# RG-LRU's scan dealt to a later slot of the inverse, and the last norm's weights loaded to another place

### What does this kernel compute?

```python
def rglru(xb, gb, conv_w, conv_b, wa, ba, wx, bx, lam):
    conv = causal_conv(xb, conv_w) + conv_b
    gate_r, gate_i = sigmoid(conv @ wa + ba), sigmoid(conv @ wx + bx)
    log_a = -LRU_C * gate_r * jax.nn.softplus(-lam)
    a = jnp.exp(log_a)
    inp = jnp.sqrt(-jnp.expm1(2.0 * log_a)) * (gate_i * conv)
    h = scan(a, inp)              # h_t = a_t h_(t-1) + inp_t
    return h * jax.nn.gelu(gb)

def second_block(x, ...):
    h = rms_norm_2(x, norm_mix_pre)
    ya, yb, yc, yd = attention(h), hgrn2(h), rwkv7(h), rglru(h)
    x = x + rms_norm_2(concat(ya, yb, yc, yd) @ w_out, norm_mix_post)
    h = rms_norm_2(x, norm_mlp_pre)
    ff = jnp.square(jax.nn.relu(h @ mlp_w1)) @ mlp_w2
    return x + rms_norm_2(ff, norm_mlp_post)
```

### Which lines change?

The job `("lru", 4)` is cut in two: its first instruction stays, and the wait for GpSimd's product, the scan and the multiplication with the gate become `("lru", 5)`, appended to the list, so that they fall to slot 7. The weights of the norm ahead of the MLP go to `memv[:, 1]`, their load waits for the last product `A_v` in place of the end of the mixer's use of the arena, and it is issued before the MLP's first slabs.

```diff
+        def pre_of(r):
+
+            return memv[:, 1, :] if r[0] == "mixer2" else pre_w
+
         def load_pre(e, r, src, clear=()):
...
-            e.op.dma_start(pre_w, src.partition_broadcast(P)).then_inc(pre_landed, 16)
+            e.op.dma_start(pre_of(r), src.partition_broadcast(P)).then_inc(pre_landed, 16)
...
-            e.op.scalar_tensor_tensor(stage_scratch[:, t, half(n)], x[:, t, half(n)], ROOT_D, pre_w[:, half(n)], MUL, MUL).then_inc(out_added.step(r, t, "scaled", n), 1)
+            e.op.scalar_tensor_tensor(stage_scratch[:, t, half(n)], x[:, t, half(n)], ROOT_D, pre_of(r)[:, half(n)], MUL, MUL).then_inc(out_added.step(r, t, "scaled", n), 1)
...
-                 ("lru", 4), ("attend", 0), ("attend", 1), ("attend", 2), ("turn", 3), ("attend", 3)]
+                 ("lru", 4), ("attend", 0), ("attend", 1), ("attend", 2), ("turn", 3), ("attend", 3), ("lru", 5)]
...
                 fetch(e, (M2, "w_out", k), rows(a["w_out_2"][0], 2 * OUT_ORDER[k]), out_spent(M2, k))
+            load_pre(e, M2, a["norm_mlp_pre_2"][0], [m2_product.at("A_v", 3)])
             fetch_cuts(e, until(("mlp", 0), 3))
-            load_pre(e, M2, a["norm_mlp_pre_2"][0], all_of(("arena",) + M2))
...
                     V.scalar_tensor_tensor(conv, gr, 1.0, conv, ADD, MUL).then_inc(made.step("lru_rest"), 1)
+                elif (name, i) == ("lru", 5):
                     e.wait_ge(*m2_scaled.at("lru_scaled"))
                     for j in range(2):
                         m = V.tensor_tensor_scan(gr[:, j, :], xd[:, j, 0:TOK], gi[:, j, :], 0.0, MUL, ADD)
```

### What did one profiled run look like?

How to read it: one execution, slowest core, us unless ns; L and a number is a source line. 1 busy time by engine, 2 the same in 40 slices (tenths; PEclk the granted TensorE clock), 3 DMA queues, 4 the chain that set the end, 5 groups by cost and what they waited for, 6 DMA issues and landing times.

```text
span 1919.1 us, 27224 instructions
## 1 busy us (share of the span) xinstructions
PE 1836.3 (96%) x11562; PEld 1605.0 (84%) x11562; DVE 1123.7 (59%) x1576; ACT 903.4 (47%) x1330; POOL 251.3 (13%) x207
## 2 busy tenths in 40 slices
PE   5999999999999999999999999998999999989998
PEld 5888899997788888788899999687888887758887
DVE  4677585543576666665784554556665243357665
ACT  5556655351464455455574352355554235125442
POOL 0000036431000000000014542000000022120000
PEclk9999999999999999999999999999999999599999
DMA  9564543323545664665343323436655532026551
GB/s 325 190 206 137 150 154 89 91 79 113 191 142 181 193 194 159 204 201 186 111 154 110 110 67 121 159 105 209 194 182 162 165 111 67 1 77 209 190 184 66
DMA packets 210818, 284.90 MB, mean 148 GB/s; under 512 B 7896, under 2 KB 186249, under 8 KB 210569
## 3 DMA queue, kind: packets, MB, share of 16 engines
q1 hardware_dynamic: 210697, 283.15, 46.1%
HBM read 282.09 MB, written 1.05 MB: 148 GB/s over the span
## 4 chain that ended last, share of the span: by engine, by line
PE 82%; DVE 9%; ACT 5%; issue 2%; POOL 1%; DMA 1%; SPq 0%; DVEq 0%; POOLq 0%; ACTq 0%
PE psum L972 18%; PE psum L485 11%; PE psum L486 10%; PE psum L487 10%; PE psum L974 8%; DVE weights_lo L433 3%; PE psum L1447 3%; PE psum L1377 3%; PE psum L1393 3%; PE psum L1482 2%; ACT weights_hi L426 1%; PE psum L1382 1%; PE psum L971 1%; DVE arena L2058 1%; PE psum L1461 1%
## 5 line engine op out<-in xcount | busy, mean ns | idle before, releaser
L972 PE MATMUL psum<-x_hi_lo,weights_hi 128*128 128x512 f32 x1504 | 531.3, 401 | 2.9 <-DVE arena L1115 2.5
L433 DVE TENSOR_TENSOR weights_lo<-weight_ring,weights_hi 128x2048 fp32r<-128x2048 f32 x192 | 434.0, 2289 | 143.8 <-ACT weights_hi L426 143.8
L426 ACT CAST weights_hi<-weight_ring 128x2048 fp32r<-128x2048 f32 x192 | 359.7, 1907 | 27.1 <-DVE xnT L2196 10.3
L974 PE MATMUL psum<-x_hi_lo,weights_lo 128*128 128x256 f32 x1316 | 371.7, 282 | 0.0
L972 PEld LDWEIGHTS psum<-x_hi_lo,weights_hi 128*128 128x128 f32 x1504 | 277.0, 190 | 56.9 <-DVE weights_lo L433 2.7
L974 PEld LDWEIGHTS psum<-x_hi_lo,weights_lo 128*128 128x128 f32 x1316 | 251.4, 191 | 7.5
L978 ACT COPY arena<-psum 128x256 f32<-128x256 f32 x188 | 69.4, 372 | 274.6 <-PE psum L972 274.0
L485 PE MATMUL psum<-weights_hi,h_hi_lo 128*128 128x512 f32 x480 | 187.9, 391 | 1.7 <-DVE h_hi_lo L3040 1.1
L487 PE MATMUL psum<-weights_hi,h_hi_lo 128*128 128x512 f32 x480 | 186.8, 389 | 0.0
L486 PE MATMUL psum<-weights_lo,h_hi_lo 128*128 128x512 f32 x480 | 186.8, 389 | 0.0
L486 PE MATMUL psum<-weights_lo,x_hi_lo 128*128 128x256 f32 (+1 forms) x544 | 161.8, 298 | 0.0
(11 more groups left out here) (484 smaller groups left out, 3465.0 us busy)
## 6 DMA issues: line engine op xcount, KB each, us to landing
weight_ring<-in_ffn_gate SPq DMA_DIRECT2D x44, 1024.0 KB, 5.4
weight_ring<-in_ffn_up SPq DMA_DIRECT2D x44, 1024.0 KB, 5.5
weight_ring<-in_ffn_down SPq DMA_DIRECT2D x44, 1024.0 KB, 5.0
weight_ring<-in_w_in SPq DMA_DIRECT2D x44, 1024.0 KB, 5.8
weight_ring<-in_mlp_w SPq DMA_DIRECT2D x32, 1024.0 KB, 5.4
weight_ring<-in_w_out SPq DMA_DIRECT2D x12, 1024.0 KB, 5.0
weight_ring<-in_xattn_k SPq DMA_DIRECT2D x8, 1024.0 KB, 5.5
weight_ring<-in_xattn_v SPq DMA_DIRECT2D x8, 1024.0 KB, 5.3
```

What stands on the lines that cost most here:

```text
L426: e.op.copy(hi_of(key), ring_t[:, slot_of(key), :]).then_inc(hi_cut.step(key), 1)
L433: e.op.tensor_tensor(w_lo[:, slot_of(key), :], ring_t[:, slot_of(key), :], hi_of(key).bitcast(F32), SUB).then_inc(lo_cut.step(key), 1)
L972: m = T.matmul(psum[:, b, :], part(0, k), flat(x_hl[:, k]), start=k == 0, stop=k == KD - 1)
L974: T.matmul(psum[:, b, 256:512], part(1, k), x_hl[:, k, 0, :], start=False, stop=False)
```

### How fast was the old version?

| | |
|---|---|
| median of three runs | 1917.02 us (1916.3 to 1922.45) |
| profiled execution, own time | 1920.87 us |
| its span in the trace | 1919.1 us |
| TensorE busy | 1836.3 us (96%) |
| VectorE, ScalarE busy | 1123.7 us (59%), 903.4 us (47%) |
| TensorE on the chain that ended last | 82% |
| VectorE on that chain | 9% |

### What was predicted before the run?

TensorE was taken to bound the kernel except where it waits. The terms, 3.8 - 0.8 + 12 + 4.4 = 19.4 us, gave 1897.6 us, set to 1899.0 because the clock may still fall partly; range 1891 to 1910 us.

### Faster or slower?

The kernel now needs 0.65% less time.

| | before | after |
|---|---|---|
| median | 1917.03 us (1916.3 to 1922.45, 4 runs) | 1905.8 us (1903.56 to 1909.89, 4 runs) |
| ratio to before | | 0.9935, 95% interval 0.9916 to 0.9953 |
| profiled execution, own time | 1920.87 us | 1905.8 us |
| its span in the trace | 1919.1 us | 1904.0 us |

The executions of one and the same program scatter by several microseconds, with their mean granted clock (before: 0.980 at 1920.87 us; after: 0.984 at 1909.89 us, 0.988 at 1903.56 us). The profiled execution of before lies 3.8 us above its median, that of after on it. So the two traces are 15.1 us apart and the medians 11.2 us.

The account below looks back on a forecast made before the run.

Parts of the forecast that it names:

- The scan out of the way, 3.8 us: Second mixer's inverse: with the scan dealt later, XT's updates end near 1624.7 and TensorE's wait goes, about 3.8 us saved.
- 0.8 us given back at the new place: Before the next level's update: scan and product, some 2 us of VectorE, meet 1.42 us of idle; 0.8 us lost.
- 12 us if the clock holds: From the inverse's gap on: clock at 0.50 for about 45 us, some 35 of them TensorE's; 12 us back if it holds.
- The load, 4.4 us: End of the mixer: norm's weights loaded long before, so TensorE turns the first tile at once; 4.4 us saved.
- The strongest way to be slower, 1924 us: Gap a level later, clock low into the output products: costs 15 us over the 8 saved; chance of slower 0.02.

### Why the prediction came out as it did

The forecast was 1899 us, about 18 us off, from four terms: 3.8 us for a scan that stood in the way, 0.8 us given back, 12 us from TensorE's clock, 4.4 us from an earlier load. Measured were 1905.8 us and 11.2 us by the medians (ratio 0.9935, interval 0.9916 to 0.9953), inside the range of 1891 to 1910 us. The main cause of the gain is the scan's move: alone it took 8.3 us off a kernel of 1919.9 us (ratio 0.9957, 0.9940 to 0.9975), its own wait of 3.84 us and one level of the inverse at full clock in place of half (4.9 us by the traces), less a new wait of 1.15 us; the load alone took off 4.2 us (0.9978, 0.9967 to 0.9989).

**The scan out of the way, 3.8 us: right.** VectorE had sat idle until GpSimd's product was there, with an update behind it on which TensorE waited. With the scan later in VectorE's stream, the point where TensorE goes on to level 4 comes 3.84 us sooner, and no wait is left there.

**0.8 us given back at the new place: right in kind.** The scan now delays the next level's update, and TensorE waits 1.15 us for it.

**12 us if the clock holds: the step that failed.** The prediction took TensorE's stop of 3.8 us for the place where the clock falls, and so expected that, without the stop, it would mostly hold. It fell again, 7 us later, and stayed at 0.50 for some 20 us in place of some 44. By the traces that returned 8.3 us, and not all of it is shown to be the scan's doing. Level 4 of the inverse, which now runs at full clock, gave 4.9 us. The other 3.5 us lie where the trace before has a second low stretch, of 10.2 us; a traced execution with the load moved and the scan in its old place (1910.77 us) has no such stretch. The 12 us were read from an execution of 1920.87 us with that stretch in it and taken off a median of 1917.0 us; by the medians (11.2 us in all), with 3.84, 1.15 and 5.03 us for the other terms, some 3.5 us are left for the clock.

The fall does not need the new wait: with the scan one slot later, behind level 4's update, the wait was gone, and the clock fell all the same, at about 1633.5 us, in a microsecond in which TensorE was busy without a pause. In the change's own trace the window from 1632 to 1633 has a mean of 0.96, so the clock fell within its last 0.1 us, while TensorE's last product ended at 1632.95: the fall came with the stop, not behind it. In all five traces in which the clock fell in this place, between levels 4 and 5 of the inverse, it fell 2.0 to 2.2 us after the start of level 4's second set of products, whether TensorE then stopped, went on to level 5 or began added products. With five 128x128 products of constants, which nobody reads, added behind that set, seven of ten executions took less than 1900 us (medians of 1897.3 and 1898.0 us). In the one of them that was traced (1897.98 us) the clock stayed up, and the stretch from level 5 to the output products took 8.2 us less than in the change. So the price was not too high (4.9 us returned in level 4, 8.2 us still lost); the condition was wrong. How the added products hold the clock is not shown: in the other traced execution of that kernel it fell just as they began. What in TensorE's work lets the clock fall stays open, too: eighteen 64x64 products in the same place gave 1902.0 to 1913.5 us, neither one thing nor the other.

The Trainium skill (TensorE: Matmul & The Clock Gate, "What's actually happening") says that the clock is set by how busy TensorE has been recently, and lists two levels. The trace agrees on the levels, 0.50 and 1.00 wherever a window is not cut by a change. On how busy, the rows differ from a plain reading: with the scan one slot later the clock fell in a microsecond that the profile shows as 100% busy with 64x64 products.

**The load, 4.4 us: right in size, with a part that was not counted.** VectorE's 5.21 us and TensorE's 3.13 us of waiting went, and what the prediction named as next ends last now: ScalarE's casts and squares and VectorE's low parts, for which TensorE waits 1.01 us. By the traces it is 5.03 us, alone 4.2 us. But 1.4 of the 5.03 us are the clock's: before, it stood at 0.50 from 1727.8 to 1731.2 us, behind TensorE's wait, and four output products took 3.26 us in place of 1.88. With the scan moved alone this fall is there, with the load moved alone it is not. The load also stands ahead of the MLP's first slabs in the one queue, which are now issued from 1648.6 us on in place of 1600.6; they are first read at 1701.70, and ScalarE's wait for a slab there is 0.47 us (0.36 before), so that costs next to nothing.

**The strongest way to be slower, 1924 us**, by a gap one level later with the clock low into the output products: the gap and the fall came, but the clock was back by about 1653 us, before them.

### What carries over to other kernels?

An instruction that waits for a far result delays everything behind it in its engine's instruction stream that is ready; deal it to a slot where its input has long been there and where what stands behind it isn't wanted at once. A load that waits for a buffer which comes free late is better given one that comes free early. When a wait is seen beside a fall of TensorE's clock, do not book the clock's time as gain until a run without the wait shows the clock held: here some two thirds of the forecast hung on it (12 of 18 us). And compare the low stretches of more than one execution before pricing them from a trace: here one of 10.2 us stood in the traced execution before and not in that with the load alone.

### What did the runs show of the hardware?

- The clock can fall while TensorE is busy without a pause: with the scan one slot later it fell between 1633 and 1634 us, and TensorE had been busy for all of the three microseconds before (the last stop ended at 1630.4).
- It can stay low although TensorE is busy: in the change, 4.00 of 4.00 us in each window from 1636 to 1652 us, at 0.50.
- The clock's course differs between executions of one program: the kernel with five added 128x128 products took 1895.3 to 1899.4 us in four of its first five executions, at a mean clock of 0.991 to 0.993, and 1904.9 us at 0.987 in the other. A single trace of such a kernel can show the rare case.
- Less waiting need not save time: the scan one slot later removed 1.15 us of waiting, and its median lies 4.1 us above the change's (1909.89 against 1905.8 us, from different occasions; the ratios to before, 0.9955 and 0.9935, have intervals that overlap). Its trace has a second low stretch, from 1684.7 to 1698.3 us, which that of the change has not.
